# A two-layer hybrid decoder step in which value pages of the second to fourth sequence are asked for between key pages

### Which function is being tuned?

```python
past = cache_kv[l][page_table].reshape(n_seq, n_pages * PAGE_SIZE, CACHE_W)
# columns: [dsa k | dsa v | indexer k | nsa cmp k | nsa cmp v | nsa sel k | nsa sel v]
xs, sr, sw, sh = _layer(xs, PAST_LEN, past, state_win[l], state_hgrn[l], lbs[l], *lw)
...
# _dsa_attend
sel = lax.top_k(score, n_top)[1]
kg, vg = take(k, sel), take(v, sel)
o = jnp.einsum('btkgj,btjkd->btkgd', jax.nn.softmax(s, axis=-1), vg.astype(jnp.float32))
...
# _nsa_cmp_sel
ck = _compress(kvh(fck, NSA_KV_HEADS), ...)
cv = _compress(kvh(fcv, NSA_KV_HEADS), ...)
sel = lax.top_k(imp, n_top)[1]
o_sel = jnp.einsum('btkgj,btkjd->btkgd', jax.nn.softmax(s2, axis=-1), vg.astype(jnp.float32))
```

### Which lines change?

The values of sequences 1 to 3 are no longer asked for behind the keys of sequence 7. Each of the two queues asks for one of them behind the keys of units 0 and 2 of each of the sequences 2 to 7, twelve in all. The three window value transfers of GpSimd move to stand behind the keys of sequences 2 to 4, and the wait for the spill stands one sequence earlier. The number of transfers and their sizes stay the same.

```diff
+        def load_value(engine, l, s, i, odd, pages):
+
+            engine.dma_start(V[:, s, i, :, :], key_and_selected(page_rows(l, pages[s, i]), 128)).then_inc(v_in[odd], 16)
+
         def load_keys(engine, l, s, odd, pages):
 
             for k in range(4):
@@
                 engine.dma_start(kst[:, u % 4, odd, 0:128], pg[:, 0:128]).then_inc(page_in[u % 4][odd], 16)
                 engine.dma_start(kst[:, u % 4, odd, 128:512], pg[:, 320:704]).then_inc(page_in[u % 4][odd], 16)
+                if s >= 2:
+                    for n in ((2 * (s - 2) + k // 2,) if k % 2 == 0 else ()):
+                        load_value(engine, l, 1 + n // 4, 2 * (n % 4) + odd, odd, pages)
@@ sync
                 for s in range(NS):
                     if s:
                         load_keys(sp, l, s, 0, pages)
-                    if s == 2:
+                    if s == 1:
                         sp.wait_ge(spill_out[0], l * 16 + 16)
...
-                for s in range(1, 4):
-                    load_values(sp, l, s, 0, pages)
@@ gpsimd
                 for s in range(NS):
                     if s:
                         load_keys(pool, l, s, 1, pages)
-                    if s == 2:
+                    if s == 1:
                         pool.wait_ge(spill_out[0], l * 16 + 16)
-                for s in range(1, 4):
-                    load_values(pool, l, s, 1, pages)
-                    window_values(pool, l, s)
+                    if 2 <= s < 5:
+                        window_values(pool, l, s - 1)
                 pool.wait_ge(dc_p.sem, dc_p(l, "h 7"))
```

### Where does the old version spend its time?

One profiled execution on the slowest core, in us unless ns is written; L12 is line 12 of the kernel. 1 busy time (PEld: TensorE's weight loads), 2 busy tenths in 40 slices (PEclk: granted clock), 3 DMA queues, 4 the chain that ended last, 5 costly groups with the idle time before them and its releaser, 6 DMA issues.

```text
span 1182.3 us, 20776 instructions
## 1 busy us (share of the span) xinstructions
PE 1092.9 (92%) x7574; PEld 887.1 (75%) x7574; DVE 595.9 (50%) x1427; ACT 425.9 (36%) x873; POOL 200.9 (17%) x361
## 2 busy tenths in 40 slices
PE   9999998999897799999789999989988978999998
PEld 7887777876585687788568887778766757778887
DVE  3103378878566775214111033788785667742231
ACT  2133532246432675320011335322554326752200
POOL 0200040011022346300020000300111233471000
PEclk9999999999998899999899999999999979999999
DMA  6654358545363689955244643585554547898542
GB/s 179 179 124 125 96 176 248 126 120 159 109 187 92 200 245 268 269 168 148 74 106 142 148 120 113 167 243 123 134 148 127 167 133 220 240 275 261 152 142 73
DMA packets 242723, 192.89 MB, mean 163 GB/s; under 512 B 117822, under 2 KB 224350, under 8 KB 241342
## 3 DMA queue, kind: packets, MB, share of 16 engines
q1 hardware_dynamic: 227358, 140.38, 43.4%
q0 software_dynamic: 15264, 51.19, 13.3%
HBM read 179.10 MB, written 20.80 MB: 169 GB/s over the span
## 4 chain that ended last, share of the span: by engine, by line
PE 74%; DVE 11%; ACT 5%; DVEq 3%; issue 3%; SPq 2%; DMA 2%; ACTq 1%
PE ps L853 21%; PE ps L1006 12%; PE ps L1350 7%; PE ps L1368 5%; PE ps L1230 4%; PE ps L1214 4%; DVE arena L2157 2%; PE ps L1029 2%; PE ps L1254 2%; PE ps L1140 2%; DVE arena L2162 1%; ACT arena L1393 1%; PE ps L1321 1%; SPq L541 1%; PE ps L896 1%
## 5 line engine op out<-in xcount | busy, mean ns | idle before, releaser
L853 PE MATMUL ps<-hT,slab 128*128 128x264 f32 (+1 forms) x1280 | 295.8, 389 | 2.2 <-DMA slab<-in_w_in_dram 2.2
L1393 ACT ACTIVATE arena<-ps 64x256 f32<-64x256 f32 (+17 forms) x348 | 184.7, 552 | 270.4 <-PE ps L1360 73.7
L853 PEld LDWEIGHTS ps<-hT,slab 128*128 128x128 f32 (+1 forms) x1280 | 241.4, 191 | 45.3 <-DMA slab<-in_w_in_dram 2.6
L1006 PE MATMUL ps<-hT,slab 128*128 128x264 f32 x768 | 187.6, 402 | 2.8 <-DVEq L2133 2.8
L1006 PEld LDWEIGHTS ps<-hT,slab 128*128 128x128 f32 x768 | 148.7, 197 | 36.9 <-issue 6.8
L554 POOL DMA_DIRECT2D arena<-in_cache_kv_dram x64 | 34.5, 539 | 397.0 <-PE ps L950 237.6
L1350 PE MATMUL ps<-Y,slab 128*128 128x264 f32 x384 | 85.8, 386 | 0.0
L1350 PEld LDWEIGHTS ps<-Y,slab 128*128 128x128 f32 x384 | 73.0, 190 | 12.5
L1230 PE MATMUL ps<-arena,w 128*128 128x128 f32 x512 | 73.4, 291 | 7.8 <-ACT arena L1393 5.6
L2157 DVE COPY arena<-ps 64x256 f32<-64x256 f32 x96 | 60.7, 633 | 34.2 <-PE ps L1254 33.2
L1230 PEld LDWEIGHTS ps<-arena,w 128*128 128x128 f32 x512 | 65.9, 202 | 12.7 <-DVE arena L2162 6.7
(11 more groups left out here) (383 smaller groups left out, 1438.6 us busy)
## 6 DMA issues: line engine op xcount, KB each, us to landing
slab<-in_w_in_dram SPq DMA_DIRECT2D x48, 1024.0 KB, 5.8
slab<-in_w_in_dram SPq DMA_DIRECT2D x80, 256.0 KB, 3.9
arena<-in_cache_kv_dram SPq DMA_DIRECT2D x64, 192.0 KB, 4.4
arena<-in_cache_kv_dram POOLq DMA_DIRECT2D x64, 192.0 KB, 4.4
arena<-in_cache_kv_dram POOLq DMA_DIRECT2D x64, 128.0 KB, 6.4
arena<-in_cache_kv_dram SPq DMA_DIRECT2D x64, 128.0 KB, 6.2
slab<-in_w_branch_dram SPq DMA_DIRECT2D x16, 512.0 KB, 6.0
slab<-in_w_out_dram SPq DMA_DIRECT2D x8, 1024.0 KB, 4.9
```

The costliest lines, as they stand in the source:

```text
L853: last = mm(ps[0:job[3], n % 2, 0:LT], v[:, k, job[2]:job[2] + job[3]], hT[:, k, :], start=(k == 0), stop=(k == KD - 1))
L1006: last = mm(ps[:, bank, 0:LT], v[:, k, (d % 2) * 128:(d % 2) * 128 + 128], hT[:, k, :], start=(k == 0), stop=(k == KD - 1))
L1393: return A(out, in_, ACT.Copy, scale=scale)
```

### How long did it take before?

| what | value |
|---|---|
| time, median of 3 runs | 1180.84 us (1180.57 to 1185.91) |
| the profiled execution's own time | 1183.94 us |
| span of the profile | 1182.3 us |
| PE busy | 1092.9 us (92%) |
| PE's weight loads busy | 887.1 us (75%) |
| DVE busy | 595.9 us (50%) |
| ACT busy | 425.9 us (36%) |
| POOL busy | 200.9 us (17%) |
| share of the chain that ended last | PE 74%, DVE 11%, ACT 5%, DMA 2% |
| value pages (L572) | 64 from SP and 64 from POOL, 128 KB each, median 6.2 and 6.4 us from issue to landing |
| key pages, the larger part (L566) | 64 and 64, 192 KB each, median 4.4 us |

### What was expected?

The prediction took TensorE, not the transfers, to bound the page stage. Its terms summed to 0 us for two layers, with 0.7 us left for an occasional late key, giving 1181.5 us, range 1176.5 to 1189.0 us.

### What happened to the run time?

New time over old: 1.0063, so slower.

The changed kernel took 1189.1 us (median; 1185.39 to 1191.77) against 1180.57 us before (1177.36 to 1185.91), a ratio of 1.0063 with a 95% interval of 1.0033 to 1.0094. The change makes the kernel slower by 0.6%, about 7.4 us. The time lies 0.1 us above the upper edge of the range given (1189.0 us), at the price of the rival (1189 us), and not at the forecast 1181.5 us.

The account below looks back on a forecast made before the run.

Parts of the forecast that it names:

- the rival: Page stage: window values push demand past the engines, keys fall behind, TensorE waits some 4 us a layer, 1189 us; slower 0.24.
- TensorE sets the time in the stage, the transfers don't: Steady page stage: TensorE busy 19.86 of 20 us at full clock, DMA share only 0.82 at 241 GB/s.
- Taking the pages from behind the keys gains 0 us: Behind the stage: 24 pages, 3.1 MB, about 11 us of transfers were already hidden, so 0 us gained.
- The added pages bring the share to 1.01, just under what the engines can do: Page stage: four value pages per sequence add 0.19 of DMA share to 0.82, giving 1.01 under the 1.05 reached.
- A key has 9.4 us from request to use, so 3.0 us are spare: Page stage: key issued at 412.07 is read at 421.46; slowest transfer took 6.4 us, leaving 3.0 us spare.
- 0.7 us left for an occasional late key: Page stage: allowance of 0.7 us for an occasional late key, beside a sum of 0 us for two layers.
- A value pair ahead of a key costs 0.9 us and is absorbed: Page stage: value pair ahead of a key adds 256 KB, 0.9 us at 282 GB/s, within 3.0 us spare.

### Why the prediction failed in its mechanism, though its range nearly held

The forecast was no change, 1181.5 us; the kernel became slower by 0.63% (0.33 to 0.94%). The top of the stated range, 1189.0 us, had been put where the rival stood, and the rival came true: 1189.1 us is just outside it, and 1.0063 times the 1180.84 us known at the time, 1188.3 us, just inside. That the range nearly held says nothing for the mechanism behind the forecast.

**The main cause.** The value pages' bytes make the key pages land later, in a stage where the keys have hardly any room, and TensorE waits for them. The change asks for 24 pages of 128 KB and three window transfers of 256 KB per layer (3.9 MB) between the keys. The DMA share in the middle of the stage rose from 0.82 (241 GB/s) to 1.02 (307 GB/s), the median landing of the larger key transfer from 4.4 and 4.1 us to 5.2 and 5.3 us in the two layers, and the chain of waits went through a key transfer of 6.79 us. From the third unit of the third sequence (unit 10 of 32) to the last compression, the two page stages took 127.9 us in place of 121.4, 6.5 of the 7.8 us between the two profiled spans. TensorE's waits ahead of the transposes of keys in this part rose from 0.7 to 6.2 us, and each of them ends within 0.1 us behind the landing of a key transfer. With only the value pages between the keys and the window transfers left behind, the kernel was still slower by 0.56% (0.40 to 0.72%), at the same mean granted clock of 0.971, and that length was 126.3 us.

What was brought in between the keys, in MB per layer, against the growth of that length and these waits (0.7 us before):

| between the keys | MB per layer | growth, us | us per MB | waits for keys, us |
|---|---|---|---|---|
| window transfers alone | 0.8 | 1.5 | 1.9 | 2.4 |
| window transfers and 16 rows of each page | 1.2 | 2.7 | 2.3 | 3.2 |
| the same with two such requests a page | 1.6 | 2.3 | 1.5 | 2.3 |
| window transfers and SyncE's 12 pages | 2.4 | 3.8 | 1.6 | 4.1 |
| the 24 pages alone | 3.1 | 4.9 | 1.6 | 5.2 |
| the change: both | 3.9 | 6.5 | 1.7 | 6.2 |
| both, the pages behind the keys of the second and fourth units | 3.9 | 4.1 | 1.0 | 4.7 |

With the pages in the change's places the growth follows the bytes and not the number of requests. The last row, with the same bytes, shows that the place counts too, and the waits show where. With the change 5.7 of the 6.2 us of waits stand at the second and fourth units of a sequence, whose keys follow a value page; with the pages moved by one unit, 4.1 of 4.7 us stand at the first unit, whose keys follow one then. The fourth unit is the tightest without any page, too: the one wait of 0.7 us before stands there, and with the small requests all or most waits do; that the waits left it when the pages moved is what speaks for the page right ahead of the keys. Each row is one trace with two layers, whose growths differ by up to 1.2 us, so neighbours aren't told apart. The times agree in the large and not in every place: SyncE's pages with the window transfers gave 1.0015, below the small requests with 1.0036 and 1.0020. The Trainium skill (DMA: Bandwidth & Descriptors, section Issuing engines are not separate DMA queues) says that transfers started by different engines end up on the same 16 DMA engines and interleave. By that rule, the trace agrees: SyncE's pages alone left a growth of 3.8 us, beside 1.5 for the window transfers alone, so about half of what all pages cost, although GpSimd's own queue carried none of them. Two of the waits there, 0.75 and 0.79 us, ended with GpSimd's own key transfers, which landed after 6.0 and 7.1 us.

Point by point:

1. *TensorE sets the time in the stage, the transfers don't.* Right for the kernel before (19.86 of 20 us busy, and waits for keys of 0.7 us in all from unit 10 on), and no longer right after (19.18 of 20 us, with 6.2 us of such waits). The state before was taken as if it had a margin.

2. *Taking the pages from behind the keys gains 0 us.* Right. With these 24 pages left out altogether, the kernel took 1.0021 of the time before (0.9999 to 1.0044), and from the last compression to the multiplications of the new row 29.85 us passed in the second layer, against 29.83 before. (In the first layer it was 29.85 against 31.23 us, where the granted clock was 1.00 against 0.94.) The transfers behind the stage were hidden and stay hidden; the idle DMA time that the change makes there (share 0.36 from 460 to 480 us) is worth nothing.

3. *The added pages bring the share to 1.01, just under what the engines can do, so the stage isn't held up.* The size was near: 1.02 was measured, with a window transfer in the stretch that the 1.01 left out; the pages alone gave 0.94 in the same 20 us. The conclusion was the wrong step. A mean share that still fits says only that the bytes get through in time on average. It says nothing of how long one transfer takes. That grew by 0.8 and 1.2 us at the median while the share was still below the 1.05 that the prediction had read as reachable. The median isn't the measure either: with the pages alone it was only 0.3 and 0.5 us longer, and the kernel lost 0.56% all the same.

4. *A key has 9.4 us from request to use, so 3.0 us are spare.* This was a misreading and the step that failed first. The request at 412.07 was paired with the transposes at 421.46, which belong to the next unit but one; its own come at 417.59. The room is 5.5 us, and 5.7, 5.1 and 5.5 us for the three units that follow. Against a median landing of 4.4 and a slowest of 6.4 us that is about 1 us at the median and less than nothing at the tail; the kernel before already waited 0.7 us for one late key. Had it been read so, a landing later by any amount would have gone into the sum: the sum held 0 us for it, with 0.7 us left for an occasional late key, where 6.5 us were measured.

5. *A value pair ahead of a key costs 0.9 us and is absorbed.* It isn't absorbed: most of the waits stand at units whose keys follow a value page. The order alone has a part at most. With the pages asked for behind the keys of the second and fourth units, in place of the first and third, the kernel was still slower by 0.44% (0.18 to 0.70%), and the length was 125.5 us in place of 127.9. The requests as such aren't it: two small ones a page held GpSimd for 1.15 us ahead of each such key, longer than the change's 0.71 us, and the length was 123.7 us.

6. *The rival: keys fall behind, some 4 us a layer, 1189 us.* This is what happened. The stage's late part grew by 2.6 us in the first layer and 3.9 us in the second, and the time was 1189.1 us. Its condition, window values on top that push demand past the engines, wasn't needed, since the pages alone gave 0.56%. The chance of 0.24 given to slower rested on the misread room of point 4, which hid how near the rival was.

What stays open is the small rest: requests with an eighth of the bytes kept 2.7 us of growth where the window transfers alone had 1.5, and that 1.2 us is no more than the two layers of one trace differ by. How much of a page's effect is its bytes beside the keys, and how much the keys' later place in the queue behind them, no run separates. Another 1.3 us of the profiled difference lies behind the second stage, with a granted clock of 0.91 in place of 1.00. The kernel before had the same longer way (31.23 us at a clock of 0.94) in its first layer, so this isn't shown to come from the change.

### What carries over to other kernels?

Before moving transfers from a place where nothing waits for them into a loop that streams its own input, find the loop's room: the time from one request to the use of that same buffer, with request and use paired by following the buffer (here the last use of the ring slot, the request, the next use), and set beside it the median and the slowest landing. Here the two were within about a microsecond, and the added bytes showed up although the mean share of the DMA engines still fitted: some 1.6 us for two layers per added MB a layer, and 1.0 us where the pages stood behind the keys of the second and fourth units. Look next at the keys that are asked for right behind an added transfer, since most of the waits appeared there. The transfers that were already hidden behind other work gained nothing by being asked for earlier.

### What did the runs show of the hardware that wasn't expected?

- The landing of a 192 KB transfer of keys grew with the load while the mean share was still rising: median 4.4 us in the first layer's stage at a share of 0.82 and 241 GB/s (420 to 440 us), 5.2 us at 1.02 and 307 GB/s.
- In waits that the profile calls "issue" TensorE was waiting for a key: all eight ahead of the transposes with the change end 0.09 us behind a landing.
- The way from the last compression to the multiplications of the new row took 29.83 us in one layer of the kernel before, at a granted clock of 1.00, and 31.23 us in the other, at 0.94.
- A request by GpSimd took 0.71 us for 128 rows and 0.53 us for 16 rows, so at an eighth of the rows its cost fell by a quarter; SyncE's took 0.38 and 0.33 us.
- Pages asked for as 112 rows landed at a median of 7.1 us, whole pages of 128 rows in the same run at 5.6 and 6.0 us. Why wasn't tried; the two stood at different places in the program.
